# A decoder block with a hierarchical mixture of experts: adaLN rounds 2 and 3 summed on GpSimd, convolution sums in PSUM, and the router fed from the raw residual sum

## The chip, the cores and the metric

The kernel runs on one core of a Trainium2 chip. Five engines work side by side, each with its own queue and tied together by semaphores: TensorE (PE), VectorE (DVE), ScalarE (ACT), GpSimd (POOL) and SyncE (SP, which here only issues transfers). The metric is the device time of one execution in microseconds; the kernel before took 567.27 us (median of three runs, 565.52 to 567.88).

## The reference

One block over a sequence of 512 tokens of width 1024, all in float32:

```python
mod = silu(c) @ w_ada + b_ada            # 1024 -> 6 x 1024
sh1, sc1, gt1, sh2, sc2, gt2 = split(mod, 6)
h = rms_norm(x, g_mix) * (1 + sc1) + sh1
z = h @ w_in                             # 1024 -> 2048
y_conv = silu(group_layer_norm(causal_conv31(z_a * sigmoid(z_g)) + conv_b))
u, v = split(gelu(z_sgu)); y_sgu = u * (tril(w_s) @ layer_norm(v) + b_s)
x = x + gt1 * (concat(y_conv, y_sgu) @ w_out)
h = rms_norm(x, g_ffn) * (1 + sc2) + sh2
grp = argmax(h @ w_coarse + b_coarse)    # 1 of 4 groups
e0, e1 = top2((h @ w_fine + b_fine)[grp])# 2 of its 8 experts
x = x + gt2 * sum over e0, e1 of gate * (silu(h @ w_gate) * (h @ w_up)) @ w_down
out = rms_norm(x, g_final)
```

The convolution is depthwise, with 31 taps over 512 channels. There are 32 experts of hidden width 256.

## The kernel before

**Order of the work.** Every engine's program is written out by hand, in the order in which it runs; semaphores are the only ties. No planner moves anything.

**adaLN.** `w_ada` (1024 x 6144) is taken in three rounds of 2048 columns, two of the six vectors each. A round has eight units, one for every slice `k` of the contraction; a unit is a 1 MB transfer issued by SP into one of five ring buffers (L384 to L390) and four matmuls of 128x32 by 128x512 on PE (`ada`, L1129), which accumulate in bank 4. Round 1 (units 0 to 7) precedes everything. The units of rounds 2 and 3 (8 to 23) stand on PE between the projection tiles, two after each of the tiles 3, 4, 5, 6, 10, 11, 12 and 13 (`ADA_AFTER`, L66). (The code counts rounds from 0; the change's name counts from 1.) `mod_rows` on DVE (L777) adds the bias to a finished sum.

**Mixer.** The projection `h @ w_in` is sixteen tiles z0 to z15 of eight float32 matmuls each (`z_tile`, L1164): z0 to z7 give the convolution's values and gates by turns, z8 to z11 the SGU's v, z12 to z15 its u. They cycle through banks 0 to 3. Between them stand the turns of the SGU weights (after z7), their row sums (after z8), the spread of gt1 (`gt1_spread`, after z9 and z10), and the group norm of the convolution's first two channel tiles: `ln_centre(0)` after z11, `ln_variance(0)` after z12, `ln_spread_of(0, j)` after z13 and z14. Then come the SGU's mixing matmuls, `ln_centre(1)`, and `mix(t, h, half)`, the output projection of token tile t (of four), column half h, in two halves of the contraction: half 1 takes the SGU's channels, half 0 the convolution's.

**DVE in the mixer.** The convolution is 31 taps for each of four channel tiles (`conv`, L811); a tap reads the padded input `y_pad`, multiplies by a column and adds the running sum `y_cat`; both lie in SBUF. Channel tiles 0 and 1 are begun one by one (18 taps each) and finished together; 2 and 3 alternate. Between the taps stand the gates (`glu`), the SGU weights' mask, `sgu_biases`, the layer norm of v (`v_centre`, `v_variance`, `v_norm`), the reciprocals (`ln_recip`) and `ln_norm`. PE's `ln_centre(1)` waits for the last tap.

**SP in the mixer.** In order: x, adaLN units 0 to 7, the four parts of `w_in`, units 8 to 20, the eight rows of `sgu_b`, `w_out` (behind `router_packed`, five small copies on POOL), units 21 to 23, experts 0 and 1, and, as room comes free, experts 2 to 5.

**Router.** For each token tile, DVE adds the gated mix to x (`residual`, L927), ACT squares and takes the root (`norm2`, L681), DVE takes the reciprocal and writes the normed tile (L938), ACT stores it to `xn_rows`, PE turns it (`turn_xn2`), ACT and DVE write the modulated h in eight pieces of 128x128 (`h2_out`, `router_in`), and PE multiplies it by the router's weights (`route`). When all four tiles have logits, DVE works out the choice for the whole batch (L969 to L1001) up to `hot16`, the mask of chosen experts, and PE counts the places (`count`). The picks, gathers and experts follow. In the expert stage the weights go through a ring of six slots; slot 0 is reloaded when expert 0's gate and up matmuls are done (`reload`, L427).

Of the kernel before, what the change touches and what calls it, by code (L numbers as in the profile page):

```python
# [33 lines left out]
def build_block(nc, x, c, w_ada, b_ada, g_mix, w_in, conv_w, conv_b, conv_ln_g, conv_ln_b,  # L34
# [31 lines left out]
    ADA_AFTER = {3: (8, 9), 4: (10, 11), 5: (12, 13), 6: (14, 15), 10: (16, 17), 11: (18, 19), 12: (20, 21), 13: (22, 23)}  # L66
# [10 lines left out]
    with ExitStack() as ctx:  # L77
# [61 lines left out]

        xn2 = ring_at(o + 8192, 2 * D).rearrange("p (b k n) -> p b k n", b=2, k=KC)  # L140
# [18 lines left out]

        xg = work[:, 0:XG * D].rearrange("p (b k n) -> p b k n", b=XG, k=KC)  # L160
# [6 lines left out]
        coarse8 = rt(T * 8).rearrange("p (t n) -> p t n", t=T)  # L167
        top_c = rt(T * 8).rearrange("p (t n) -> p t n", t=T)
        top_ci = rt(T * 8, U32).rearrange("p (t n) -> p t n", t=T)
        c_exp = rt(T * 8).rearrange("p (t n) -> p t n", t=T)  # L170
        neg_max = rt(T)
        p_grp = rt(T)
        grp = rt(T)
        grp_hot = rt(T * G).rearrange("p (t g) -> p t g", t=T)
        fine_m = rt(T * NE).rearrange("p (t g e) -> p t g e", t=T, g=G)
        fine_s = rt(T * EG).rearrange("p (t e) -> p t e", t=T)
        top_f = rt(T * 8).rearrange("p (t n) -> p t n", t=T)
        top_fi = rt(T * 8, U32).rearrange("p (t n) -> p t n", t=T)
        gate_k = rt(2 * T).rearrange("p (k t) -> p k t", k=2)
        expert_k = rt(2 * T).rearrange("p (k t) -> p k t", k=2)  # L180
        e_diff = rt(T)
        hot0 = rt(T * NE).rearrange("p (t e) -> p t e", t=T)
        hot1 = rt(T * NE).rearrange("p (t e) -> p t e", t=T)
        place = rt(T * (NE + 1)).rearrange("p (t e) -> p t e", t=T)
        hot16 = rt(T * NE // 2, F16).rearrange("p (t e) -> p t e", t=T)
# [56 lines left out]
        mod_cols_in = [sem(f"mod_cols_in{r}") for r in range(2)]  # L242
# [34 lines left out]
        xn2_ready = sem("xn2_ready")  # L277
# [7 lines left out]
        neg_max_ready = sem("neg_max_ready")  # L285
# [94 lines left out]
        def _(sp):  # L380
# [3 lines left out]
            def ada_unit(n):  # L384
                b = n % ADA_BUFS
                old = n - ADA_BUFS
                if old >= 0:
                    sp.wait_ge(ada_used, old + 1)
                r, k = n // KC, n % KC
                sp.dma_start(ada_buf(b), ada_v[:, k, r * ROUND:(r + 1) * ROUND]).then_inc(ada_in[b], 16)  # L390
# [5 lines left out]
            for n in range(KC, 2 * KC + ADA_BUFS):  # L396
                ada_unit(n)
# [9 lines left out]
            for n in range(2 * KC + ADA_BUFS, ROUNDS * KC):  # L407
                ada_unit(n)
# [45 lines left out]
        def _(pool):  # L454
# [44 lines left out]

            pool.wait_ge(consts_in, 16 * N_CONST)  # L500
# [5 lines left out]
            copied.then_inc(router_packed, 1)  # L506

# [63 lines left out]
        def _(act):  # L571
# [32 lines left out]
            def mod_cols(r, rows, pairs):  # L604

                act.wait_ge(mod_rows_ready, r + 1)
                for q, v in pairs:
                    part = slice((q % 2) * P // 2, (q % 2) * P // 2 + P // 2)
                    act.dma_start(mod_col[part, v, :], rows[32 * q:32 * q + 1, :].rearrange(
                        "o (p k) -> o p k", k=KC)).then_inc(mod_cols_in[r - 1], 16)  # L610
# [30 lines left out]
            def ln_squares(pair):  # L641
                for j in range(2):
# [3 lines left out]
                    act.activation(ln_sq[:, j, :], ps[:, 5 + j, :], ACT.Square).then_inc(ln_squared, 1)  # L646
                    act.copy(ln_yc[:, j, :], ps[:, 5 + j, :]).then_inc(ln_copied, 1)
# [5 lines left out]
            for n in range(2 * CT, 4 * CT):  # L653
                act.wait_ge(z_done, n + 1)
                dst = v_sb[:, n - 2 * CT, :] if n < 3 * CT else y_cat[:, n - 2 * CT, :]
                act.activation(dst, ps[:, n % 4, :], ACT.Gelu_apprx_tanh).then_inc(gelu_ready, 1)
                if n == 2 * CT + 2:
                    mod_cols(1, mod1, [(q, 0) for q in (2, 3)])
                if 9 <= n < 11:
                    act.wait_ge(gt1_spread, n - 8)  # L660
                    act.copy(gt1b[:, (n - 9) * HALF:(n - 8) * HALF], ps[:, 7, :]).then_inc(gt1_ready, 1)
# [4 lines left out]
                if n == 12:  # L666
# [14 lines left out]
            def norm2(t):  # L681
                row = xn2[:, t % 2].rearrange("p k n -> p (k n)")
                act.wait_ge(x2_ready, 2 * t + 2)
                if t >= 2:
                    act.wait_ge(xn2_stored[t % 2], 16)
                    act.wait_ge(xn2_turned, t - 1)
                link(act.activation(row, x_sb[:, t, :], ACT.Square, accum_out=stat[:, 2, t:t + 1]))
                act.activation(stat[:, 3, t:t + 1], stat[:, 2, t:t + 1], ACT.Sqrt, bias=eps_col[:],
                               scale=1.0 / D).then_inc(x2_root, 1)
                act.wait_ge(xn2_ready, t + 1)  # L690
                act.dma_start(xn_rows[t * P:(t + 1) * P, :], row).then_inc(xn2_stored[t % 2], 16)

            def h2_out(t):
                act.wait_ge(xn2_turned, t + 1)
                act.wait_ge(a2_ready, 1)
                for k in range(KC // 2, KC):
                    act.activation(y_cat[:, k, t * P:(t + 1) * P], ps[:, 4 + k // 4, (k % 4) * P:(k % 4 + 1) * P],
                                   ACT.Identity, bias=mod_col[:, 0, k:k + 1], scale=a2_col[:, k:k + 1]
                                   ).then_inc(h2_act, 1)

            norm2(0)
            norm2(1)
            h2_out(0)
            norm2(2)
            h2_out(1)
            h2_out(2)
            norm2(3)
            h2_out(3)

            act.wait_ge(neg_max_ready, 1)  # L710
# [3 lines left out]
            act.wait_ge(diff_ready, 1)  # L714
            act.activation(e_diff, e_diff, ACT.Exp).then_inc(diff_exp, 1)
            act.wait_ge(gt2_spread, 1)
            act.copy(gt2_exp, ps[:, 0, :]).then_inc(gt2_ready, 1)
# [40 lines left out]
        def _(dve):  # L758
# [18 lines left out]
            def mod_rows(r, rows, bank):  # L777

                dve.wait_ge(ada_used, (r + 1) * KC)
# [31 lines left out]
            def conv(pair, first, last):  # L811

                for k in range(first, last):
                    for i in pair:
                        if k == 0:
                            dve.wait_ge(glu_ready, i + 1)
                            ins = dve.tensor_scalar(y_cat[:, i, :], y_pad[:, i, 0:S], conv_c[:, i, 0:1],
                                                    conv_c[:, i, TAPS:TAPS + 1], ALU.mult, ALU.add)
# [660 lines left out]
```

## Time and profile before

| | us |
|---|---|
| median of the three runs | 567.27 |
| the profiled execution | 563.55 |
| its span | 561.8 |
| PE busy in it | 460.2 (82%) |
| DVE busy | 235.0 (42%) |
| ACT busy | 155.3 (28%) |
| POOL busy | 84.0 (15%) |
| mean DMA rate over the span | 284 GB/s |

The profile shows one execution. A row of a timeline is a run of like instructions of one engine: start, length, engine, line, operation, output and inputs, shapes, count, and in brackets the idle time in front of it with what ended it. `ps` is PSUM; `ring`, `work` and the other names are SBUF tensors. A float32 product counts as two matmul instructions, so a z tile has x16.

### The profile page before, as it was taken

To read this page: it belongs to the slowest core of one execution; us is meant where nothing else is said; L and a number is where in the kernel's file an instruction comes from. 1 tells how busy PE (TensorE), PEld (TensorE's weight loads), DVE (VectorE), ACT (ScalarE), POOL (GpSimd) and SP (SyncE) were. 2 spreads that over 40 slices of the span, in tenths; PEclk is the share of its full clock that TensorE was granted. 3 is DMA by queue.
4 is the path that set the end of the run, shared out by engine and by line. 5 is a ranking of instruction groups with operands and counts; after the bars stand their busy time and mean duration, and the time that the engine had idled before them with its cause. 6 is when DMAs were issued, how large, how long until landed. Compare 5 with 4: busy or idle time off the path is not lost. (4 is left out here: it accounts for less than half of the span.)

```text
span 561.8 us, 7444 instructions
## 1 busy us (share of the span) xinstructions
PE 460.2 (82%) x2589; PEld 235.7 (42%) x2589; DVE 235.0 (42%) x469; ACT 155.3 (28%) x413; POOL 84.0 (15%) x109
## 2 busy tenths in 40 slices
PE   0859999999999999974689899269999998878800
PEld 0324443443335344653355455135555555445400
DVE  2120998599796425246322222112222222201147
ACT  5121000111400432223443343014443343233013
POOL 7000000000000000020322233102332323121100
PEclk9989999999999999995599899779999999889965
DMA  8999675374209971006279999989999999999365
GB/s 330 420 382 378 268 287 186 144 300 150 76 5 409 416 292 76 37 14 248 56 256 362 364 379 394 394 340 366 363 381 382 376 391 376 380 401 407 124 240 223
DMA packets 39388, 159.71 MB, mean 284 GB/s; under 512 B 7390, under 2 KB 8926, under 8 KB 28062
## 3 DMA queue, kind: packets, MB, share of 16 engines
q1 hardware_dynamic: 30688, 147.60, 68.4%
q0 software_dynamic: 5408, 8.43, 4.7%
q10 hardware_dynamic: 3230, 2.88, 1.5%
q8 instruction: 36, 0.59, 0.4%
q14 instruction: 26, 0.21, 0.1%
HBM read 154.94 MB, written 12.85 MB: 299 GB/s over the span
## 5 line engine op out<-in xcount | busy, mean ns | idle before, releaser
L1374 PE MATMUL ps<-ring,work 128*64 128x256 f32 x1056 | 130.4, 401 | 15.9 <-DMA ring<-in_w_up 10.2
L724 ACT ACTIVATE work<-ps,mod_col,a_col 128x64 f32<-128x64 f32 x264 | 81.4, 417 | 109.4 <-PE ps L1366 109.4
L1374 PEld LDWEIGHTS ps<-ring,work 128*64 128x64 f32 x1056 | 80.3, 144 | 54.0 <-issue 15.2
L1188 PE MATMUL ps<-ring 128*128 128x512 f32 x192 | 87.7, 614 | 2.8 <-DMA ring<-in_w_in 2.8
L821 DVE SCALAR_TENSOR_TENSOR work<-ring,conv_c,work 128x512 f32<-128x512 f32 x120 | 83.4, 746 | 1.2
L1032 DVE TENSOR_TENSOR work<-work,ps 128x128 f32<-128x128 f32 x33 | 9.5, 289 | 153.0 <-ACT work L730 153.0
L1386 PE MATMUL ps<-ring,work 128*64 128x512 f32 x264 | 65.0, 604 | 2.3 <-DVE work L1036 1.2
L1188 PEld LDWEIGHTS ps<-ring 128*128 128x128 f32 x192 | 36.9, 196 | 52.8 <-issue 47.6
L530 POOL DMA_INDIRECT y_rows<-work x32 | 34.4, 1074 | 152.3 <-DVE work L1041 150.0
L1277 PE MATMUL ps<-work 128*128 128x512 f32 x128 | 56.1, 594 | 0.0
L1134 PE MATMUL ps<-ring 128*32 128x512 f32 x192 | 25.2, 634 | 17.6 <-DMA ring<-in_w_ada 17.6
L1041 DVE TENSOR_TENSOR work<-ps,work 128x512 f32<-128x512 f32 x33 | 22.8, 692 | 40.0 <-PE ps L1386 40.0
L1277 PEld LDWEIGHTS ps<-work 128*128 128x128 f32 x128 | 23.9, 190 | 29.8 <-issue 29.8
L522 POOL DMA_INDIRECT work<-xn_rows,work x32 | 30.5, 954 | 36.7 <-DVE work L1028 17.2
L1366 PE MATMUL ps<-ident,work 64*128 64x64 f32 x264 | 24.4, 236 | 11.3 <-DMA work<-xn_rows,work 11.2
L1386 PEld LDWEIGHTS ps<-ring,work 128*64 128x64 f32 x264 | 20.4, 138 | 25.7 <-issue 20.1
L510 POOL CAST work<-tok_id 128x128 f16<-128x128 f32 x1 | 0.3, 331 | 189.6 <-PE ps L1277 189.6
L1185 PE MATMUL ps<-ring 128*128 128x512 f32 x64 | 28.4, 597 | 0.0
L730 ACT ACTIVATE work<-ps 128x128 f32<-128x128 f32 x33 | 9.2, 278 | 65.2 <-PE ps L1374 65.2
L1366 PEld LDWEIGHTS ps<-ident,work 64*128 64x128 f32 x264 | 20.0, 145 | 12.5 <-issue 12.0
L1023 DVE TENSOR_TENSOR work<-slot_iota,work 128x512 f16<-128x512 f32 x33 | 22.7, 690 | 5.8 <-issue 3.8
L633 ACT ACTIVATE work<-ps 128x512 f32<-128x512 f32 x4 | 2.4, 597 | 57.4 <-PE ps L1188 57.4
(178 smaller groups left out, 306.3 us busy)
## 6 DMA issues: line engine op xcount, KB each, us to landing
ring<-in_w_gate SPq DMA_DIRECT2D x32, 1024.0 KB, 18.9
ring<-in_w_up SPq DMA_DIRECT2D x32, 1024.0 KB, 23.2
ring<-in_w_down SPq DMA_DIRECT2D x32, 1024.0 KB, 20.3
ring<-in_w_ada SPq DMA_DIRECT2D x24, 1024.0 KB, 9.6
ring<-in_w_in SPq DMA_DIRECT2D x4, 2048.0 KB, 21.8
work<-in_w_out SPq DMA_DIRECT2D x1, 4096.0 KB, 13.2
ring<-y_rows SPq DMA_DIRECT2D x8, 512.0 KB, 7.2
x_sb<-in_x SPq DMA_DIRECT2D x4, 512.0 KB, 6.9
```

The lines of the kernel that those rows point to most:

```text
L522: pool.indirect_dma_start(xg[0:SLOTS, b].rearrange("p k n -> p (k n)"), None, xn_rows, bass.IndirectOffsetOnAxis(row_idx[0:SLOTS, r, 0:1], 0),
L530: pool.indirect_dma_start(y_rows, bass.IndirectOffsetOnAxis(row_idx[:, r, 1:2], 0), y_exp[:, b], None, bounds_check=4 * S - 1, oob_is_err= ...
L724: last = act.activation(dst[:, k, :], ps[:, bank, k * SLOTS:(k + 1) * SLOTS], ACT.Identity, bias=mod_col[:, 0, k:k + 1], scale=a2_col[:, k ...
L821: ins = dve.scalar_tensor_tensor(y_cat[:, i, :], y_pad[:, i, k:k + S], conv_c[:, i, k:k + 1], y_cat[:, i, :], ALU.mult, ALU.add)
L1041: dve.tensor_tensor(dst, ps[:, bank, :], gt2_exp, ALU.mult).then_inc(got, 1)
L1134: last = pe.matmul(ps[32 * q:32 * q + 32, bank, :], c_rep[:, k, :], ada_buf(n % ADA_BUFS)[:, q * HALF:(q + 1) * HALF], start=(k == 0), sto ...
L1185: last = pe.matmul(ps[:, bank, :], h_t[:, k, part], w[:, k, :], start=(k == 0), stop=(k == KC - 1))
L1188: last = pe.matmul(ps[:, bank, :], w[:, k, part], h_t[:, k, :], start=(k == 0), stop=(k == KC - 1))
L1277: last = pe.matmul(ps[:, bank, :], y_cat[:, m, t * P:(t + 1) * P], wout_sb[:, m, h * HALF:(h + 1) * HALF], start=(m == CT), stop=(m == CT ...
L1366: last = pe.transpose(ps[:, bank, k * SLOTS:(k + 1) * SLOTS], src[0:SLOTS, k, :], ident[0:SLOTS, 0:SLOTS])
L1374: last = pe.matmul(ps[SLOTS * j:SLOTS * (j + 1), bank, 0:2 * P].rearrange("p (g f) -> p g f", g=2), src[:, k, :], w[:, :, k, j * P:(j + 1) ...
L1386: last = pe.matmul(ps[SLOTS * j:SLOTS * (j + 1), bank, :], src[:, f * SLOTS:(f + 1) * SLOTS], w[:, f, j * HALF:(j + 1) * HALF], start=(f = ...
```

## The change

- `ADA_AFTER` is gone, and with it the matmuls of units 8 to 23. On POOL, `ada_sum(n)` multiplies unit n in place by its column of silu(c) and adds it to the round's first unit. PE then forms one sum a round over the partitions with a matrix of ones (`ada_total`, four matmuls): round 2's after z10 into bank 7, round 3's after z13 into bank 6, ahead of `ln_variance(0)`. The buffers follow a written list, `ADA_BUF`; SP issues units up to 19 ahead of the rows of `sgu_b` and 20 to 23 behind `w_out`. The five copies of the router's weights stand on POOL between the two rounds.
- A tap of the convolution reads its sum from a PSUM bank (4 or 5) and writes it there; the last one writes `y_cat`. From z8 on the tiles use banks 0 and 1 alone. The gt1 spreads and `ln_variance(0)`, `ln_spread_of(0, j)` move back by one or two tiles.
- The router works on the raw sum: `w_router` is scaled once by (1 + sc2) g, its product with the shift goes into the bias by a matmul (`router_bias`), PE turns x_sb itself (`turn_x2`), and the row's reciprocal root is applied to the logits.
- `xn2` is still made for the gathers, now by ACT and off the router's chain.
- The choice is made tile by tile (`route_tile`), with a count for each tile; half of the last mix stands behind `route(2)`, gt2's spread and `count(1)`.

The core of the diff:

```diff
-    ADA_AFTER = {3: (8, 9), 4: (10, 11), 5: (12, 13), 6: (14, 15), 10: (16, 17), 11: (18, 19), 12: (20, 21), 13: (22, 23)}
+    ADA_BUF = (0, 1, 2, 3, 4, 0, 1, 2, 3, 4, 0, 1, 2, 4, 0, 1, 2, 4, 0, 1, 4, 0, 1, 4)
+    LN_BANK = (2, 5)
...
-            for n in range(KC, 2 * KC + ADA_BUFS):
+            for n in range(KC, 2 * KC + 4):
                 ada_unit(n)
...
+            def ada_sum(n):
+                k, b = n % KC, ADA_BUF[n]
+                total = ada_buf(ADA_BUF[n - k])
+                pool.wait_ge(ada_in[b], 16 * ADA_BUF[:n + 1].count(b))
+                scaled = pool.tensor_scalar(ada_buf(b), ada_buf(b), c_col[:, k:k + 1], None, ALU.mult)
+                if k == 0:
+                    scaled.then_inc(ada_used, 1)
+                else:
+                    link(scaled)
+                    pool.wait_ge(ada_used, n)
+                    pool.tensor_tensor(total, total, ada_buf(b), ALU.add).then_inc(ada_used, 1)
...
-                            ins = dve.scalar_tensor_tensor(y_cat[:, i, :], y_pad[:, i, k:k + S],
-                                                           conv_c[:, i, k:k + 1], y_cat[:, i, :],
-                                                           ALU.mult, ALU.add)
+                            ins = dve.scalar_tensor_tensor(y_cat[:, i, :] if k == TAPS - 1 else ps[:, 4 + i % 2, :],
+                                                           y_pad[:, i, k:k + S], conv_c[:, i, k:k + 1],
+                                                           ps[:, 4 + i % 2, :], ALU.mult, ALU.add)
...
+            def ada_total(r, bank):
+                pe.wait_ge(ada_used, (r + 1) * KC)
+                for q in range(4):
+                    last = pe.matmul(ps[32 * q:32 * q + 32, bank, :], ones[:, 0:32],
+                                     ada_buf(ADA_BUF[r * KC])[:, q * HALF:(q + 1) * HALF], start=True, stop=True)
+                last.then_inc(ada_summed, 1)
...
+            link(dve.tensor_tensor(shifted, w_router[:], mod_col[:, 0, :].unsqueeze(2).to_broadcast([P, KC, NR]), ALU.mult))
+            link(dve.reduce_sum(w_shift, shifted.rearrange("p k n -> p n k"), AX_X))
+            dve.tensor_tensor(w_router[:], w_router[:], a2_col[:].unsqueeze(2).to_broadcast([P, KC, NR]), ALU.mult
+                              ).then_inc(a2_ready, 1)
...
+            dve.wait_ge(router_bias, 1)
+            link(dve.tensor_tensor(b_router[:], b_router[:], ps[:, 6, 0:NR], ALU.add))
             residual(0)
             residual(1)
...
+            x2_turned_in(0)
+            route_tile(0)
+            x2_turned_in(1)
             residual(2)
+            route_tile(1)
+            x2_turned_in(2)
+            route_tile(2)
             residual(3)
+            x2_turned_in(3)
+            route_tile(3)
...
+            pe.wait_ge(a2_ready, 2)
+            pe.matmul(ps[:, 6, 0:NR], ones[:], w_shift, start=True, stop=True, skip_group_check=True
+                      ).then_inc(router_bias, 1)
             mix_all(2, 0)
-            turn_xn2(0)
+            turn_x2(0)
             mix_all(2, 1)
+            pe.wait_ge(router_bias, 1)
             route(0)
-            turn_xn2(1)
+            turn_x2(1)
             mix_all(3, 0)
             route(1)
-            turn_xn2(2)
-            mix_all(3, 1)
+            count(0)
+            turn_x2(2)
+            pe.wait_ge(x2_ready, 4)
+            mix(3, 1, 1)
             route(2)
...
+            count(1)
+            mix(3, 1, 0)
+            turn_x2(3)
+            count(2)
+            route(3)
+            count(3)
```

On ACT, `square2(t)` takes the square and the root, `x2_turned_out(t)` copies half of a turned tile, and `normed2(t)` writes and stores the normed rows; for the last tile they run in this order. `route_tile` is the old batched chain for one tile, thirteen linked instructions.

## Rows read from the trace of the kernel before

**Rows 1.** Page, the span in 40 slices: busy tenths of PE.

```profile
PE   0859999999999999974689899269999998878800
```

**Rows 2.** Timeline of PE: start, length, line, count, idle time before.

```profile
37.43 30.78 PE L1188 MATMUL ps<-ring 128*128 128x512 f32 x64 [2.78 <-DMA ring<-in_w_in]
68.14 1.92 PE L1134 MATMUL ps<-ring 128*32 128x512 f32 x16
69.99 7.13 PE L1188 MATMUL ps<-ring 128*128 128x512 f32 x16
...
113.11 1.09 PE L1250 MATMUL ps<-ring,ones 128*64 128x128 f32 x16 [1.49 <-DVE ring L869]
...
183.24 3.60 PE L1277 MATMUL ps<-work 128*128 128x512 f32 x8
```

**Rows 3.** Timeline of DVE in the mixer.

```profile
86.71 0.69 DVE L806 TENSOR_TENSOR ring<-ps,work 128x512 f32<-128x512 f32 x1 [2.27 <-ACT work L633]
...
104.55 0.69 DVE L806 TENSOR_TENSOR ring<-ps,work 128x512 f32<-128x512 f32 x1 [6.55 <-ACT work L633]
...
171.49 4.06 DVE L821 SCALAR_TENSOR_TENSOR work<-ring,conv_c,work 128x512 f32<-128x512 f32 x6
178.91 0.76 DVE L912 SCALAR_TENSOR_TENSOR ps<-ps,conv_c,ring 128x512 f32<-128x512 f32 x1 [3.37 <-PE ps L1266]
```

**Rows 4.** POOL's groups by form (busy us, mean ns), and line L503 (min/median/max).

```profile
L475 POOL TENSOR_TENSOR centre<-ident,centre 128x128 f32<-128x128 f32 x1 | 0.5, 454 | 0.1
L501 POOL COPY w_router<-work 128x32 f32<-128x32 f32 x1 | 0.2, 208 | 42.2 <-DMA b_router<-in_b_fine 42.2
...
L503 POOL COPY w_router<-work x4: 236/360/729, 55.5 to 56.6; 128x64 f32<-128x64 f32 x4
```

**Rows 5.** Timelines of POOL and DVE, two places where they meet.

```profile
56.52 13.35 DVE L821 SCALAR_TENSOR_TENSOR work<-ring,conv_c,work 128x512 f32<-128x512 f32 x17
...
56.64 0.73 POOL L503 COPY w_router<-work 128x64 f32<-128x64 f32 x1
...
258.69 0.95 POOL L514 MEMSET work<- 128x1024 f32 x1 [8.00 <-PE ps L1297]
...
258.99 0.68 DVE L970 COPY work<-logits 128x16 f32<-128x16 f32 x1
```

**Rows 6.** Lines L821 and L912: duration in ns, min/median/max.

```profile
L821 DVE SCALAR_TENSOR_TENSOR work<-ring,conv_c,work x120: 739/745/753, 56.5 to 174.8; 128x512 f32<-128x512 f32 x120
...
L912 DVE SCALAR_TENSOR_TENSOR ps<-ps,conv_c,ring x4: 748/750/759, 178.9 to 183.1; 128x512 f32<-128x512 f32 x4
```

**Rows 7.** SP's timeline, and transfers with KB and us from issue to landing.

```profile
39.68 4.12 SPq L390 DMA_DIRECT2D ring<-in_w_ada  x1
...
ring<-in_w_ada SPq DMA_DIRECT2D x1, 1024.0 KB, 19.1
...
103.91 5.02 SPq L401 DMA_DIRECT2D ring<-in_sgu_b  x8
...
work<-in_w_out SPq DMA_DIRECT2D x1, 4096.0 KB, 13.2
```

**Rows 8.** Windows: busy PE, PEld, DVE, ACT, POOL, granted clock, DMA share, GB/s.

```profile
42.00:44.00 2.00, 2.00 (x4) 0.74 (x3) 0.00 (x0) 0.58 (x1) 0.00 (x0) 0.60 1.08 365
```

**Rows 9.** Timelines of PE and DVE in the routing stage.

```profile
220.00 1.04 PE L1288 MATMUL ps<-ident,ring 128*128 128x128 f32 x8
...
246.71 1.87 PE L1297 MATMUL ps<-w_router,work 128*128 128x36 f32 x16
...
251.55 1.77 PE L1288 MATMUL ps<-ident,ring 128*128 128x128 f32 x8 [2.97 <-DVE ring L938]
...
254.97 3.60 PE L1297 MATMUL ps<-w_router,work 128*128 128x36 f32 x16 [1.64 <-ACT work L697]
...
260.87 0.17 DVE L979 TENSOR_TENSOR work<-slot_iota,work 128x16 f32<-128x16 f32 x1
...
264.33 0.29 PE L1346 MATMUL ps<-work,before 128*128 128x128 f16 x1 [3.87 <-DVE work L1001]
```

More of the change, by code:

```diff
@@ L506, in _ @@
             copied.then_inc(router_packed, 1)
+            for n in range(2 * KC, ROUNDS * KC):
+                ada_sum(n)
             pool.wait_ge(mix_done, 2 * T)
@@ L645, in ln_squares @@
                         act.wait_ge(ln_normed, j + 1)
-                    act.activation(ln_sq[:, j, :], ps[:, 5 + j, :], ACT.Square).then_inc(ln_squared, 1)
-                    act.copy(ln_yc[:, j, :], ps[:, 5 + j, :]).then_inc(ln_copied, 1)
+                    bank = LN_BANK[pair] + j
+                    act.activation(ln_sq[:, j, :], ps[:, bank, :], ACT.Square).then_inc(ln_squared, 1)
+                    act.copy(ln_yc[:, j, :], ps[:, bank, :]).then_inc(ln_copied, 1)
             def ln_sqrt(pair):
@@ L685, in norm2, with x2_turned_out, normed2 @@
                     act.wait_ge(xn2_stored[t % 2], 16)
[L686 to L687 removed]
+                link(act.activation(xn2[:, t % 2].rearrange("p k n -> p (k n)"), x_sb[:, t, :], ACT.Square,
+                                    accum_out=stat[:, 2, t:t + 1]))
                 act.activation(stat[:, 3, t:t + 1], stat[:, 2, t:t + 1], ACT.Sqrt, bias=eps_col[:],
                                scale=1.0 / D).then_inc(x2_root, 1)
[L690 to L693 removed]
+            def x2_turned_out(t):
                 act.wait_ge(xn2_turned, t + 1)
[L695 to L710, printed above, removed]
+                act.copy(y_cat[:, KC // 2:KC, t * P:(t + 1) * P], ps[:, 5, :].rearrange("p (k n) -> p k n", k=KC // 2)
+                         ).then_inc(h2_act, 1)
+            def normed2(t):
+                act.wait_ge(x2_rstd, t + 1)
+                link(act.activation(xn2[:, t % 2], x_sb[:, t, :].rearrange("p (n k) -> p k n", k=KC), ACT.Copy,
+                                    scale=stat[:, 7, t:t + 1]))
+                act.dma_start(xn_rows[t * P:(t + 1) * P, :], xn2[:, t % 2].rearrange("p k n -> p (k n)")
+                              ).then_inc(xn2_stored[t % 2], 16)
+            square2(0)
+            square2(1)
+            x2_turned_out(0)
+            normed2(0)
+            x2_turned_out(1)
+            normed2(1)
+            square2(2)
+            x2_turned_out(2)
+            normed2(2)
+            square2(3)
+            x2_turned_out(3)
+            normed2(3)
+            act.wait_ge(diff_ready, T)
             for t in range(T):
@@ L961, in _ @@
-            logits_out(1)
+            route_tile(1)
+            x2_turned_in(2)
+            route_tile(2)
             residual(3)
-            logits_out(2)
-            router_in(3)
-            logits_out(3)
-            dve.wait_ge(logits_ready, T)
-            link(dve.memset(coarse8, -3.0e38))
-            link(dve.tensor_copy(coarse8[:, :, 0:G], logits[:, :, 0:G]))
-            for t in range(T):
-                last = dve.max(top_c[:, t, :], coarse8[:, t, :])
-            link(last)
@@ L995, in _ @@
-            link(last)
-            wide = slot_iota[:, 0:NE].unsqueeze(1).to_broadcast([P, T, NE])
-            for k, hot in enumerate((hot0, hot1)):
-                last = dve.tensor_tensor(hot, wide, expert_k[:, k, :].unsqueeze(2).to_broadcast([P, T, NE]),
-                                         ALU.is_equal)
-            link(last)
-            dve.tensor_tensor(hot16, hot0, hot1, ALU.add).then_inc(hot_ready, 1)
+            x2_turned_in(3)
+            route_tile(3)
+            dve.sem_inc(diff_ready, T)
```

261 lines of the change are left out of this document (126 added, 135 removed).

## The prediction

> **What bounds the kernel now.** I read the slices of the page first, then each engine's timeline, the durations, and the clock by windows. PE is full from 37 to 248 us [rows 1]: the whole mixer is a queue of matmuls. Eight of its gaps between projection tiles hold two adaLN units each, 1.92 us a pair, 1.85 from one start to the next [rows 2]. DVE is nearly as full: of its idle time before the convolution ends, 2.27 and 6.55 us wait for a gate sigmoid, hence for PE [rows 3]. A shorter PE queue thus shortens DVE's too, until one of them meets something else. From 248 to 264 us PE waits for the router's chain [rows 9]. Behind that the experts stream 3 MB of weights each, and their first reload waits for the first expert's matmuls; so a shift of the routing's end moves the end of the kernel by as much.
>
> **Part 1: adaLN on GpSimd.** Removed from PE: 16 units at 0.92, 14.8 us. Added: two sums of four matmuls, 1.9. Net -12.9, if nothing makes PE wait.
>
> Where PE would then be: z7 ends at 96.6 instead of 103.7 (four pairs less). DVE takes its third gate without the 2.27 wait and the fourth after some 1.6 instead of 6.55. It reaches the SGU weights at 105.7, so PE's wait of 1.49 before the row sums [rows 2] becomes 1.2. Five more tiles at 7.1, the weight transposes (1.0), row sums (1.1), bias spreads (1.1), ln_centre (1.9) and the first adaLN sum put z13's end at 146.3. There PE waits for round 2's sum: call its readiness T2.
>
> After T2, in PE's order: the sum 1.0, ln_variance 1.0, z14 7.1, spread 0.5, z15 7.1, spread 0.5: 17.3 behind T2 (DVE's reciprocal, v_norm and taps fit beside it). Then DVE: one norm 0.6 and six taps 4.06 [rows 3], to 21.9; ln_centre(1) on PE 1.9; beside it DVE's four SGU product pairs at 1.4, to 27.5; the last matmuls of mix(0,0,1), to T2 + 28.1. Before, that mix ended at 186.8 [rows 2]. With T2 at or below 146.3 the mixer is thus 12.4 us shorter, every us above costs one, and it breaks even at T2 = 158.7.
>
> GpSimd's price. The trace has no such op at 2048 elements. One-input copies took 208 ns at 32 elements and 236 (shortest) at 64 [rows 4]: 0.18 us fixed and 0.86 ns an element, so 1.94 us at 2048. The only two-input op took 454 ns at 128 [rows 4]; with the same 0.18, 2.14 ns an element, 4.56 us. Ends: the add no dearer per element than the copy, a unit of 4.0; or the 454 ns proportional to size above a start of 0.1, 5.7 us, and the multiply midway between copy and add, 3.2, a unit of 9. I take 1.94 + 4.56 + two gaps of 0.07 = 6.65 a unit, nearest to the rows, and keep both ends.
>
> Start: unit 8 is issued at 39.68 and lands 19.1 later [rows 7], at 58.8; this part of SP's queue is unchanged. Round 1: 2.0 + 7 x 6.65 = 48.6, to 107.4. The router copies, behind it now: 1.5, to 108.9. Round 2: 48.6, to 157.5.
>
> The port. A GpSimd copy of 0.24 us that began beside a DVE tap with two SBUF inputs took 0.73 and ended as the tap did; a DVE copy beside a memset took 0.68 instead of 0.2, and ended with it [rows 5]. So the two engines exclude each other there, both ways. With the sums in PSUM a tap has one SBUF input, and I take that as free. The two forms cost DVE the same: 745 and 750 ns [rows 6]; 120 taps, +0.6 us, and as much for the longer link of the 34 unpaired ones; ends 0 and +5, hidden by DVE's slack below. Left with two SBUF inputs in GpSimd's time are the four v_centre subtractions, 0.7 each: GpSimd +2.8. Hence **T2 = 160.3**.
>
> The Trainium skill, page "SBUF — State Buffer", section "Who interferes with whom", says more against this change: the pair is an exclusive lock held for a whole instruction, so each v_centre may also wait for all of a GpSimd add. By it DVE would lose some 2.5 us four times. Without a lock on either side T2 would be 157.5 and the result 2.8 us less. The rows above show the lock with short ops; no row here has a long one.
>
> DVE's waits for GpSimd are hidden either way: it would be at ln_recip(0) near 147.6, PE's variance comes at T2 + 2, a slack of some 14 us. If that cover were gone (fast GpSimd) they would cost at most 4 x the current op, 8 us.
>
> PE so waits from 146.3 to 160.3, and such a pause costs the clock: before z0 the same queue idled, its first 64 matmuls took 30.78 instead of 4 x 7.07 = 28.3 [rows 2], and the granted clock, at its level of 1.2 GHz, was back at 2.4 only in the slice from 42 us on [rows 8]. I add 2.5. Mixer: 160.3 - 158.7 + 2.5 = **+4.1**.
>
> Queues moved past: on SP the eight sgu_b rows (5.02 us of issue, [rows 7]) now stand behind unit 19, which waits for round 1's end, 107.4; they land about 115, DVE wants them at 112: 3 us, inside the slack. w_out waits for the router copies, is issued near 113 and takes 13.2 [rows 7]; it is read at 180. Unit 20 goes out behind it at 118, lands by 129, and GpSimd wants it at 131. Round 1's sum is wanted by PE at 121. None binds at this pace. The z tiles share two banks instead of four; a gelu is done 0.7 us after its tile, six before its bank is wanted: 0.
>
> **Part 2: the router.** Let R be the start of mix(2,0,1), formerly 220.0 - 7.0 = 213.0 [rows 9]. The new bias product waits for w_router's scaling (1.6 us of DVE, inside its wait for the first mix), but stands on PE after the last mix of tile 1, and DVE starts residual(0) only after it. mix(2,0,1) needs the first residual half: 0.3 + 0.3 + 1.45, **+2.1** us of PE idle (ends 0 and 4).
>
> From R on, before: mixes done at 33.7 (246.7), hot16 ready at 51.3 (264.3) [rows 9]. New: 4 x 7.0 of mixes, three turns at 0.9, three routes at 1.7, counts and gt2 1.3: last mix done at 37.1, 3.4 later, since route(2) and gt2 now precede it. Per-tile routing on DVE (13 linked ops at 0.21, [rows 9], 2.7 us) runs beside mixes. Behind the last mix: residual half 1.5; turn 1.1; square and sqrt on ACT run beside it, then its copy, to 40.9; route(3) 1.9 at full and 3.6 at half clock [rows 9], I take 2.8; the tile's chain 2.7, and 0.5 for the memset's lock [rows 5]: hot16 at 46.9 against 51.3. Removed there are the square, sqrt, scaling (1.43) and eight h2 ops ahead of the turn, and three quarters of the batched chain. Then hot1, row values and picks as before. Sum: -4.4 + 2.1 = **-2.3** (ends -5 and +3). The xn_rows store lands 4 us after route(3) starts; its gather waits for picks until after that: hidden.
>
> The turns now read x_sb every eighth element. The Trainium skill, same page, section "Door 1: The DMA port swizzle", says that consecutive f32 accesses should share a 16-byte line; by it each turn would cost up to another 1.0 us, four in all. No row of PE here reads with such a step, and I leave it at 0; as the other end I take a turn at half clock, 1.77 instead of 1.04 [rows 9], +3 for four.
>
> Sum: +4.1 - 2.3 = +1.8. The profiled execution took 563.55 (span 561.8 and 1.75 around it), 3.7 below the median 567.27; so 565.4 for such an execution, and a median of **569.1**.
>
> **Rivals.** A (forecast): GpSimd at 6.3 to 7 us a unit paces the mixer. Its own range is -4 to +8, 563 to 575. Chance 0.45.
>
> B: GpSimd keeps ahead. At 5.6 us a unit T2 is 145, PE never waits, no clock is lost: -12.4 - 2.3 = -14.7, **552.6**. For it: the add's slope rests on one point [rows 4]. Against it: that point, and that a unit would have to be 1.05 us cheaper. The kernel is faster by more than 2.8 us from 6.3 a unit down. Chance 0.25.
>
> C, the slower side: the multiply by a column isn't as cheap as a copy. At 3.2 us a unit is 7.9, T2 = 58.8 + 6.4 + 14 x 7.9 + 4.3 = 180.1, PE idles 34 us at z13: +23.9 - 2.3, **589**; at the upper end of 9 a unit it is 604. It is slower by more than 2.8 us from 6.75 a unit on. For it: no row shows a multiply; each 0.1 us of a unit is 1.4 us of kernel. Chance 0.25.
>
> D: PSUM sums don't free the port, so the change doesn't do what it says. GpSimd op and tap alternate: 30 ops of 97 us plus 30 taps of 0.67, T2 at 178, DVE with some 90 of its 120 taps still to do, 60 us, and its other work of 17: the convolution ends near 255 instead of 176, about +77, **644**. Against it: a tap is left with one SBUF tensor. Chance 0.05.
>
> **How the numbers follow.** About 0.5% (2.8 us) is what a measurement of this kernel can tell from no change. Faster by more: B and 0.10 of A, 0.35. Within: 0.23 of A, 0.02 of C, 0.25. Slower: 0.12 of A, 0.23 of C, 0.05 for D: 0.40. The likeliest one's own range: 563 to 575. The range for 8 in 10 takes in B and the nearer half of C: 552 to 592; both ends are the unknown price of a unit.
>
> **What would show it.** GpSimd multiplies near 1.94 and adds near 4.56; its last unit at 160; PE idle of some 14 us behind z13 ended by GpSimd; the clock low after it; mix(0,0,1) done near 191; hot16 ready 49 us behind the end of tile 1's mixes instead of 51.3; taps still 750 ns. Wrong it is if the unit isn't 6.65, if the wait stands elsewhere, or if taps lengthen or wait beside GpSimd.

## The result and the profile after

The changed kernel took **621.94 us** (median of four executions, 621.39 to 622.44) against 566.82 before, run side by side: a ratio of 1.099, 95% interval 1.096 to 1.102. The forecast was 569.1 with a range of 552 to 592, and faster or equal was given 0.60. It was wrong in size and in sign. The profiled execution's span is 620.5 us against 561.8, so 58.7 us have to be found.

The page of the changed kernel: first the two rows of busy tenths and the granted clock in 40 slices, then the groups of GpSimd's two operations and of PE's sums over the partitions (busy us, mean ns, idle time before them and its releaser).

```profile
PE   0869999623840398989925999936999997978810
...
POOL 6001999999999600000140232220322322211110
PEclk9989999958785599999966999987999998979875
...
L505 POOL TENSOR_SCALAR ring<-ring,c_col 128x2048 f32<-128x2048 f32 x16 | 87.1, 5443 | 46.4 <-DMA ring<-in_w_ada 46.4
...
L511 POOL TENSOR_TENSOR ring<-ring 128x2048 f32<-128x2048 f32 x14 | 63.2, 4512 | 1.2
...
L1163 PE MATMUL ps<-ring,ones 128*32 128x512 f32 x16 | 3.9, 1057 | 50.0 <-POOL ring L511 50.0
```

Where [rows 1] showed one unbroken block of nines, PE now has two holes, and POOL stands at nine from the fifth to the thirteenth slice. The group L505 says why: a multiply takes 5.44 us, where 1.94 was forecast. The add, 4.51, is what was forecast (4.56). Most of their time is charged to that engine by name: PE spent 50.0 us in front of L1163, all of it released by POOL. The clock's row drops to 5 in both.

PE's timeline shows the waits that make the first hole (16.42 and 11.77 us) and the second (33.58 us), and what followed (start, length, line, operation, count, idle time and releaser):

```profile
135.06 1.93 PE L1163 MATMUL ps<-ring,ones 128*32 128x512 f32 x8 [16.42 <-POOL ring L511]
...
157.18 2.07 PE L1274 MATMUL ps<-ring,ones 1*128 1x512 f32 x2 [11.77 <-DVE ring L808]
...
211.90 1.93 PE L1163 MATMUL ps<-ring,ones 128*32 128x512 f32 x8 [33.58 <-POOL ring L511]
...
242.87 1.05 PE L1238 MATMUL ps<-ring 128*32 128x512 f32 x4
...
269.25 0.31 PE L1357 MATMUL ps<-ring,ones 128*128 128x36 f32 x2
271.36 7.13 PE L1306 MATMUL ps<-work 128*128 128x512 f32 x16 [1.81 <-DVE x_sb L969]
...
317.41 0.21 PE L1333 MATMUL ps<-centre,before 128*128 128x32 f16 x1 [3.58 <-DVE centre L1000]
...
330.45 1.08 PE L1396 MATMUL ps<-ident,work 64*128 64x64 f32 x8 [8.50 <-DMA work<-xn_rows,work]
...
334.10 5.41 PE L1404 MATMUL ps<-ring,work 128*64 128x256 f32 x32 [1.32 <-ACT work L749]
```

Read as anchors, these rows divide the 58.7 us. (a) mix(0,0,1) ends at 242.9, where `ln_variance(1)` follows it (L1238, 242.87); before it ended at 186.8: **+56.1**. (b) From there to the last count, which takes hot16: 74.5 us, before 77.5: **-3.0**. (c) From that count to expert 0's first gate and up matmul (334.10): 16.7 us, before 11.3: **+5.4**. (d) From there to the end of the span 286.4, before 286.2: +0.2. The sum is 58.7.

For (c), PE's timeline at the same place in the kernel before:

```profile
271.93 1.09 PE L1366 MATMUL ps<-ident,work 64*128 64x64 f32 x8 [3.18 <-DMA work<-xn_rows,work]
...
275.58 4.75 PE L1374 MATMUL ps<-ring,work 128*64 128x256 f32 x26 [0.95 <-ACT work L724]
```

SP's timeline there:

```profile
254.30 0.33 SPq L353 DMA_DIRECT2D ring<-in_w_gate  x1
```

and SP's timeline in the changed kernel:

```profile
40.04 95.22 SPq L390 DMA_DIRECT2D ring<-in_w_ada  x12
135.31 5.02 SPq L401 DMA_DIRECT2D ring<-in_sgu_b  x8
...
316.77 0.33 SPq L354 DMA_DIRECT2D ring<-in_w_gate  x1
```

A window of 2 us of the changed kernel (busy PE, PEld, DVE, ACT, POOL, granted clock, DMA share, GB/s):

```profile
320.00:322.00 2.00, 0.73 (x12) 0.57 (x12) 2.00 (x7) 0.00 (x0) 0.69 (x1) 0.50 1.01 422
```

The load at 316.77 is expert 5's, 3 MB. SP issues it when the last row of `xn_rows` is stored. Before, that was at 254.30, ten us ahead of hot16, and the load was in before the gathers of token rows went out at 268 (from 264 to 268 us nothing was transferred). Now the stores end the routing (the last is issued at 314.02), so the load goes out 4.5 us ahead of the first gather (321.3). In the window the transfers run at 422 GB/s, with the 16 DMA engines fully taken, just where the gathers are issued. PE's wait for a gathered row is 8.50 us instead of 3.18.

DVE, last: its timeline around the layer norm of v.

```profile
142.35 1.13 DVE L882 SCALAR_TENSOR_TENSOR ring<-ps,conv_c,ring 128x128 f32<-128x128 f32 x4 [32.10 <-DMA ring<-in_sgu_b]
143.39 0.68 DVE L861 TENSOR_REDUCE ring<-ring 128x8 f32<-128x512 f32 x1
144.10 1.82 DVE L862 SCALAR_TENSOR_TENSOR ring<-ring 128x512 f32<-128x512 f32 x1
...
172.44 3.54 DVE L862 SCALAR_TENSOR_TENSOR ring<-ring 128x512 f32<-128x512 f32 x1
...
215.97 3.35 DVE L889 RECIPROCAL ring<-ring 64x512 f32<-64x512 f32 x1 [30.90 <-ACT ring L671]
```

DVE's groups by form, the taps:

```profile
L851 DVE SCALAR_TENSOR_TENSOR ps<-ring,conv_c,ps 128x512 f32<-128x512 f32 x116 | 80.6, 748 | 1.2
```

A tap costs 748 ns, as forecast, beside a GpSimd that never pauses. The centring of v (L862, two inputs in SBUF) takes 1.82 to 3.54 us instead of 0.69: it waits for GpSimd's multiply, which all four of them meet. The rows of `sgu_b` stand in SP's queue behind unit 19, which waits for a buffer of round 1; they came after 135 instead of near 115, DVE waited 32.10 us for them, and PE 11.77 us for what DVE makes next. This wait of 11.77 us costs nothing of its own: GpSimd's second sum is later still.

### The profile page after: what moved, and what is told of

It is laid out like the page before. It is cut to its first block and busy times, and to the rows that moved or that the text cites. A ratio compares the mean times of both kernels' runs of the same rounds, so it can differ in the third digit from the quotient of the medians.

```text
span 620.5 us, 7274 instructions
## 1 busy us (share of the span) xinstructions
PE 450.4 (73%) x2479; PEld 234.1 (38%) x2479; DVE 243.5 (39%) x480; ACT 160.3 (26%) x405; POOL 232.5 (37%) x139
## 5 line engine op out<-in xcount | busy, mean ns | idle before, releaser
L1404 PE MATMUL ps<-ring,work 128*64 128x256 f32 x1056 | 132.8, 407 | 15.8 <-DMA ring<-in_w_up 11.8
L505 POOL TENSOR_SCALAR ring<-ring,c_col 128x2048 f32<-128x2048 f32 x16 | 87.1, 5443 | 46.4 <-DMA ring<-in_w_ada 46.4
L1404 PEld LDWEIGHTS ps<-ring,work 128*64 128x64 f32 x1056 | 82.3, 147 | 54.2 <-issue 14.3
L549 POOL DMA_INDIRECT y_rows<-work x32 | 33.8, 1056 | 152.1 <-DVE work L1062 149.7
L851 DVE SCALAR_TENSOR_TENSOR ps<-ring,conv_c,ps 128x512 f32<-128x512 f32 x116 | 80.6, 748 | 1.2
L1416 PE MATMUL ps<-ring,work 128*64 128x512 f32 x264 | 62.8, 593 | 1.2 <-DVE work L1057 1.2
L511 POOL TENSOR_TENSOR ring<-ring 128x2048 f32<-128x2048 f32 x14 | 63.2, 4512 | 1.2
L1306 PE MATMUL ps<-work 128*128 128x512 f32 x128 | 57.4, 598 | 2.3 <-DVE x_sb L969 1.8
L1163 PE MATMUL ps<-ring,ones 128*32 128x512 f32 x16 | 3.9, 1057 | 50.0 <-POOL ring L511 50.0
L1396 PE MATMUL ps<-ident,work 64*128 64x64 f32 x264 | 24.6, 237 | 16.5 <-DMA work<-xn_rows,work 16.4
L1416 PEld LDWEIGHTS ps<-ring,work 128*64 128x64 f32 x264 | 20.1, 137 | 23.8 <-issue 17.8
```

What stands on the lines that cost most here:

```text
L505: scaled = pool.tensor_scalar(ada_buf(b), ada_buf(b), c_col[:, k:k + 1], None, ALU.mult)
L511: pool.tensor_tensor(total, total, ada_buf(b), ALU.add).then_inc(ada_used, 1)
L549: pool.indirect_dma_start(y_rows, bass.IndirectOffsetOnAxis(row_idx[:, r, 1:2], 0), y_exp[:, b], None, bounds_check=4 * S - 1, oob_is_err= ...
L851: ins = dve.scalar_tensor_tensor(y_cat[:, i, :] if k == TAPS - 1 else ps[:, 4 + i % 2, :], y_pad[:, i, k:k + S], conv_c[:, i, k:k + 1], ps ...
L1306: last = pe.matmul(ps[:, bank, :], y_cat[:, m, t * P:(t + 1) * P], wout_sb[:, m, h * HALF:(h + 1) * HALF], start=(m == CT), stop=(m == CT ...
L1396: last = pe.transpose(ps[:, bank, k * SLOTS:(k + 1) * SLOTS], src[0:SLOTS, k, :], ident[0:SLOTS, 0:SLOTS])
```

## The experiments

The theories: **F**, the length of GpSimd's multiply alone makes the mixer late; **P**, the router's half behaves as forecast, and its gain is eaten by expert 5's load; **E**, that load, ahead of the gathers, costs the 5 us. Each has a rival, below.

**Halves.** `router_only` is the kernel before with the second part of the change alone: adaLN's 16 units back on PE, convolution sums in SBUF, the old tile order.

```diff
+    ADA_AFTER = {3: (8, 9), 4: (10, 11), 5: (12, 13), 6: (14, 15), 10: (16, 17), 11: (18, 19), 12: (20, 21), 13: (22, 23)}
...
-            def ada_sum(n):
```

> The kernel with the router's half of the change alone: adaLN on PE, convolution sums in SBUF, z tiles in four banks as before. Theory P (the parts add: mixer +56.1 us from GpSimd, routing chain -3.0, first gather +5.4): +2.4 us over the kernel before, hot16 ready 3 us earlier than there and the first expert's matmuls some 2.4 later. Rival Q (the first gather's delay belongs to the late mixer, not to the router): the chain's gain stays, -3.0.

Measured: 567.29 us, ratio 1.002, interval 0.999 to 1.005. Span 566.1, and PE's wait for the gathers:

```profile
276.67 1.08 PE L1363 MATMUL ps<-ident,work 64*128 64x64 f32 x8 [8.15 <-DMA work<-xn_rows,work]
```

Expert 0 starts 16.4 us behind the last count (263.97 to 280.32): the long gather wait comes with the router's half, and with no slow GpSimd near. P's +2.4 us (ratio 1.004) lies inside the interval, Q's -3.0 (0.995) outside. The chain's own gain can't be read in this one execution: two of its mixes took 8.83 and 5.36 us instead of 7.13 and 3.66, in stretches with a granted clock of 0.86 and 0.76. The trace of `router_late5`, below, shows it.

`adaln_only` is the first part alone, with the old router.

```diff
-            x2_turned_in(0)
-            route_tile(0)
...
+            turn_xn2(0)
```

> The kernel with the mixer's half alone: adaLN rounds 2 and 3 on GpSimd, convolution sums in PSUM, the old router. Theory P: the mixer's +56.1 us and nothing else, some 623 us; mix(0,0,1) done at 242.9 as with the whole change. Rival Q: +56 and the gather's +5.4, 628.

Measured: 620.26 us, ratio 1.095, interval 1.090 to 1.099.

```profile
211.63 1.94 PE L1179 MATMUL ps<-ring,ones 128*32 128x512 f32 x8 [34.00 <-POOL ring L524]
...
328.82 1.08 PE L1411 MATMUL ps<-ident,work 64*128 64x64 f32 x8 [3.35 <-DMA work<-xn_rows,work]
```

All of the loss is in this half: PE's hole is the same 34 us, and the gather wait is the short one, as in the kernel before. The time lies 3 us under P's 623; Q's 628 falls.

**The multiply left out.** `no_multiply` is the whole change without GpSimd's sixteen multiplies (adaLN's rounds 2 and 3 are then plain sums of w_ada's rows); the fourteen adds and all transfers stay.

```diff
-                scaled = pool.tensor_scalar(ada_buf(b), ada_buf(b), c_col[:, k:k + 1], None, ALU.mult)
```

> The whole change without GpSimd's 16 multiplies by the column of silu(c) (left out altogether: the sums are of unscaled units). Theory M (the multiply at 5.44 us is the whole error of the unit's price): a unit costs 4.58, the last is done near 126, PE never waits behind z13, T2 + 28.1 falls back to 174.5 for mix(0,0,1); with -3.0 and +5.4 behind it the time is 10 us under the kernel before, near 557. Rival L (the port: adds beside DVE also hold things up): v_centre waits and DVE reaches the end of the convolution late, 560 to 567.

Measured: 558.93 us, ratio 0.987, interval 0.983 to 0.990.

```profile
144.56 1.07 PE L1161 MATMUL ps<-ring,ones 128*32 128x512 f32 x8
...
174.13 1.05 PE L1236 MATMUL ps<-ring 128*32 128x512 f32 x4
```

There is no idle time before the second sum, and mix(0,0,1) ends at 174.2, 12.6 us earlier than before: the gain of part 1 exists when GpSimd keeps ahead. That its size agrees with the forecast's -12.4 is luck in part: z13 ended 1.7 us earlier than forecast (144.6, not 146.3), and from there to the end of mix(0,0,1) it took 29.6 us, not 28.1. The time lies between M's 557 and L's 560. Two centrings of v did wait (4.15 and 2.51 us instead of 0.69), and the mixer's end doesn't show it. The expert stage of this run can't be compared, since other data route otherwise (1024 matmuls of experts instead of 1056).

**A faster form.** `pool_product` writes the same multiply as a product of two inputs, the second being the column broadcast along the row.

```diff
-                scaled = pool.tensor_scalar(ada_buf(b), ada_buf(b), c_col[:, k:k + 1], None, ALU.mult)
+                scaled = pool.tensor_tensor(ada_buf(b), ada_buf(b), c_col[:, k:k + 1].to_broadcast([P, 2048]), ALU.mult)
```

> The whole change, with GpSimd's sixteen multiplies written as two-input products with the column broadcast along the row: 3.60 us by the bench instead of 5.44. Theory F (the length of the multiply, and nothing else of GpSimd's part, sets the loss): 16 x 1.84 = 29.4 us less. Round 3's sum is wanted by PE at 211.9 - 29.4 = 182.5, mix(0,0,1) ends near 213.5 instead of 242.9, and expert 5's load still stands ahead of the gathers; 621.9 - 29.4 = 592.5 us. Rival H (the pace is set by something beside the ops: units that arrive late, or DVE's taps, which a two-input product locks out more than a one-input multiply did): the gain is less than 20 us, above 602, and either units of GpSimd wait for the DMA or taps are above 0.80 us.

Measured: 596.6 us (592.11 to 600.18), ratio 1.053, interval 1.046 to 1.060. PE's timeline:

```profile
183.36 1.94 PE L1163 MATMUL ps<-ring,ones 128*32 128x512 f32 x8 [19.71 <-POOL ring L511]
```

GpSimd's multiplies, as a group:

```profile
L505 POOL TENSOR_TENSOR ring<-ring,c_col 128x2048 f32<-128x2048 f32 x16 | 59.3, 3712 | 45.9 <-DMA ring<-in_w_ada 45.9
```

The sum is wanted at 183.4 against 182.5 expected. The multiplies got 27.8 us shorter (87.1 to 59.3), the sum came 28.5 us earlier, and the time fell by 25.3: F holds with 0, 3.7 and 5.44 us a multiply alike. Neither sign of H is there: taps take 748 ns, and GpSimd waits for a transfer only ahead of its first unit. The median is 4.1 us above the expectation. The profiled execution is the slowest of the four (600.18); in it two mixes of the router stage took 3.4 us longer than in the changed kernel (in stretches with a granted clock of 0.91 and 0.93, there 1.00 and 0.99), and the expert stage 3.1.

The last of the four centrings of v, on DVE, with the GpSimd operations beside it:

```profile
156.81 2.12 DVE L862 SCALAR_TENSOR_TENSOR ring<-ring 128x512 f32<-128x512 f32 x1
...
153.85 4.52 POOL L511 TENSOR_TENSOR ring<-ring 128x2048 f32<-128x2048 f32 x1
158.32 4.06 POOL L505 TENSOR_TENSOR ring<-ring,c_col 128x2048 f32<-128x2048 f32 x1
```

The centring waits for the add that is running (to 158.37) and ends at 158.93; the product that has begun meanwhile takes 4.06 us instead of 3.60. All four centrings meet an add in this way, and each time the product behind it is a long one. The other twelve products take 3.60.

**The operations by themselves.** `pool_bench` runs GpSimd's operations one after the other, with nothing else on the chip.

> Only GpSimd's operations by themselves, each behind the one before, with the other engines idle; the block's computation is left out and zeros are stored. Theory F (the multiply by a column has a slope of its own, 2.6 ns an element, whatever stands beside it): some 0.5 us at 128 elements, 1.5 at 512, 5.4 at 2048; a number in place of the column, or another tile as output, changes little. Rival G (it was slow only beside DVE and the transfers): 1.9 us at 2048, as a copy. The add is 4.5 either way; the same multiply written as two-input product with a broadcast column 4.5.

GpSimd's timeline:

```profile
6.51 0.61 POOL L63 TENSOR_SCALAR a<-a,col 128x128 f32<-128x128 f32 x1
7.21 1.56 POOL L64 TENSOR_SCALAR a<-a,col 128x512 f32<-128x512 f32 x1
...
11.80 5.44 POOL L66 TENSOR_SCALAR a<-a,col 128x2048 f32<-128x2048 f32 x1
...
22.86 5.36 POOL L68 TENSOR_SCALAR a<-a 128x2048 f32<-128x2048 f32 x1
...
29.31 1.89 POOL L71 COPY d<-a 128x2048 f32<-128x2048 f32 x1
...
33.16 4.49 POOL L74 TENSOR_TENSOR a<-a,b 128x2048 f32<-128x2048 f32 x1
37.73 3.60 POOL L75 TENSOR_TENSOR a<-a,col 128x2048 f32<-128x2048 f32 x1
```

The same multiply on ACT:

```profile
78.18 2.00 ACT L82 ACTIVATE a<-a,col 128x2048 f32<-128x2048 f32 x1 [76.17 <-POOLq L77]
```

The multiply takes 5.44 us alone, so nothing in the kernel lengthened it. The copy's 1.89 confirms the line that the forecast drew through the copies (1.94). What failed is the step from a copy to a multiply: with a column or with a fixed number (5.36), it costs 2.9 times a copy and more than an add of two tiles. The broadcast form was expected at 4.5 and took 3.60. ACT needs 2.00.

**The convolution's sums.** `conv_sbuf` is the whole change with the taps' sums back in SBUF.

```diff
-                            ins = dve.scalar_tensor_tensor(y_cat[:, i, :] if k == TAPS - 1 else ps[:, 4 + i % 2, :],
+                            ins = dve.scalar_tensor_tensor(y_cat[:, i, :],
...
-                                                           ps[:, 4 + i % 2, :], ALU.mult, ALU.add)
+                                                           y_cat[:, i, :], ALU.mult, ALU.add)
```

> The whole change with the convolution's sums back in SBUF, so that every tap again has two SBUF inputs while GpSimd works. Theory K (the two exclude each other for whole operations): one tap to each of GpSimd's 30 operations until they end, near 232 us; some 80 taps are left for after it and the kernel takes 60 to 80 us more than the changed one, about 690. Rival N (short collisions only): taps a little longer, under 640.

Measured: 664.8 us (one execution), span 663.1. DVE's timeline:

```profile
91.79 47.26 DVE L851 SCALAR_TENSOR_TENSOR work<-ring,conv_c,work 128x512 f32<-128x512 f32 x17
```

and its taps as a group:

```profile
L851 DVE SCALAR_TENSOR_TENSOR work<-ring,conv_c,work 128x512 f32<-128x512 f32 x120 | 191.6, 1645 | 1.2
```

Seventeen taps take 47.3 us instead of 13.35 [rows 5], 2.8 us each. Beside one multiply and one add of GpSimd some four go by: one waits for the add (4.87 us), one waits in the multiply (4.09), and two follow at their own length, both begun before the multiply ends. This is the slowest stretch; the sixty taps up to 183 us average 2.1. So the sums in PSUM do what they are for, worth 43 us here by one execution, and rival D of the forecast, which gave them no effect, falls. Neither size expected of this run was hit.

**Expert 5 behind the gathers.** `expert5_late` is the whole change with one wait more on SP, ahead of expert 5's load.

```diff
+            sp.wait_ge(gathered[3], 16)
             load_expert(sp, 5)
```

> The whole change, but SP issues expert 5's 3 MB only once the fourth gather has landed. Theory E (the gathers stand behind these 3 MB on the DMA engines): the first gather lands some 3.7 us after its issue, the first turn starts 5.4 earlier, 616.5 us. Rival S (the late store of the last normed tile, or the store's slower write on ACT, holds the gather): unchanged, 622.

Measured: 618.97 us, ratio 1.095, interval 1.090 to 1.099, against 1.099 for the change: 3.0 us less by the medians, where E expected 5.4. The profiled execution, the fastest of the four, has a span of 615.2, 5.3 less. The two intervals overlap, so the traces have to carry this one:

```profile
325.03 1.08 PE L1397 MATMUL ps<-ident,work 64*128 64x64 f32 x8 [3.12 <-DMA work<-xn_rows,work]
```

The gather wait is back at 3.12 us from 8.50, with nothing else altered. `router_late5` puts the same wait into `router_only`:

> The kernel with the router's half alone and expert 5's load behind the fourth gather. Theory P (chain -3.0 and nothing behind it): 3 us under the kernel before, ratio 0.995. Rival T (the reload of the ring, not the first expert, sets the expert stage, and the late expert 5 costs what it gave): ratio 1.000.

Measured: 562.67 us, ratio 0.9955, interval 0.993 to 0.998: faster than the kernel before, and clear of `router_only` (1.002). PE's timeline, where mix(0,0,1) ends and at the last count:

```profile
186.66 1.05 PE L1206 MATMUL ps<-ring 128*32 128x512 f32 x4
...
261.22 0.21 PE L1301 MATMUL ps<-centre,before 128*128 128x32 f16 x1 [3.59 <-DVE centre L976]
```

The chain takes 74.6 us against 77.5 before. Hence P: the router's half is worth some 3 us, and it spent them on the collision.

**A version that gains.** `act_scale` puts the sixteen multiplies on ACT, between the sigmoids and gelus of the tiles, leaves GpSimd the fourteen adds, and keeps expert 5 late.

```diff
+            SCALE_AFTER = {0: (8, 9, 10), 1: (11, 12, 13), 2: (14, 15, 16), 3: (17, 18), 8: (19,),
+                           10: (20, 21), 11: (22, 23)}
...
+                    act.activation(ada_buf(b), ada_buf(b), ACT.Copy, scale=c_col[:, n % KC:n % KC + 1]
+                                   ).then_inc(ada_scaled, 1)
```

> The whole change, with the 16 multiplies on ACT, between its sigmoids and gelus, GpSimd keeping the 14 adds; and expert 5's load behind the fourth gather. Theory M (only the unit's price was wrong): GpSimd's last add near 144 us, PE hardly waits, mixer 12 us shorter, routing 3: 551 us, 2.6% faster than the kernel before. Rival L (with the cover gone, each v_centre waits for an add, 2 to 3 us four times): 556 to 560.

Measured: 554.39 us, ratio 0.980, interval 0.977 to 0.983. PE's timeline:

```profile
147.52 1.06 PE L1177 MATMUL ps<-ring,ones 128*32 128x512 f32 x8
...
177.08 1.05 PE L1252 MATMUL ps<-ring 128*32 128x512 f32 x4
```

ACT's multiplies, as a group:

```profile
L656 ACT ACTIVATE ring<-ring,c_col 128x2048 f32<-128x2048 f32 x16 | 31.5, 2000 | 7.7 <-DMA ring<-in_w_ada 7.7
```

PE meets the second sum without a wait and the mixer ends 9.7 us earlier than before (177.1). The time is neither M's 551 nor L's 556 to 560. L's waits are not the reason: only one of the four centrings of v waits (4.52 us, the others 0.69). The mixer misses its 12 us because PE waits 2.59 us ahead of the row sums instead of 1.45, and the next two tiles take 15.70 us instead of 14.00, with a granted clock of 0.66 from 105 to 110 us. In the profiled execution (555.8) the routing gained 1.2 us instead of 3, as one mix took 5.36 us instead of 3.66 (granted clock 0.76), and the expert stage took 2.7 longer than before, at a granted clock of 0.88 against 0.91. What lowered the clock there is open. `act_scale_early5` takes expert 5's wait out again:

> act_scale (554.4 us) without the wait that keeps expert 5's load behind the gathers. Theory E: the load stands ahead of the gathers as in the change, gathers land some 4 us later, and expert 0's matmuls start 4 to 5 us later behind the mask of chosen experts: 558.5 to 559.5. Rival S (the order of the load matters only where SP runs late): within 1 us of act_scale.

Measured: 557.6 us, ratio 0.985, interval 0.980 to 0.991; gather wait 7.85 instead of 3.39, and expert 0 starts 16.1 us behind the last count instead of 11.6. The medians differ by 3.2 us, a little less than E's 4 to 5 and more than S's 1. The ratios' intervals overlap, so the size rests on the two traces.

## Why the prediction was wrong, step by step

**The multiply's price failed.** The term "one-input copies ... so 1.94 us at 2048" priced the multiply by a column as a copy; it measured 5.44. Over sixteen units that is 56.0 us, more than the whole of the 52 by which the mixer was missed; smaller terms, below, took 4 off. Its upper end, 3.2, was chosen "midway between copy and add", which assumed without a row that an operation with one tile as input can't be dearer than one with two; so the range fell with the value. The Trainium skill, page "GPSIMD Engine Reference", section "Engine selection", says as a rule of thumb that GpSimd's one-input operations run at roughly line rate; that agrees with the copy (1.89) and not with the multiply by a column or number (5.44 and 5.36): here the measurement decides.

**The add's price held**: 4.56 forecast, 4.51 measured, although its slope rested on one point. The Trainium skill, page "GPSIMD Engine Reference", section "Elementwise — side-by-side cycle accounting", gives 4.50 us for this add; the trace agrees.

**The frame around the price held.** Start 58.8 (59.3). A unit of 5.44 + 4.51 and 0.07 of gap is 10.0 us. GpSimd's locks, put at +2.8, didn't occur: its operations have one length, and it was DVE that waited. T2 by the forecast's own sum with the measured lengths: 59.3 + 16 x 5.44 + 14 x 4.51 + 1.5 for the copies + 16 x 0.07 = 212.1; it was 211.9. From T2 to the end of mix(0,0,1) the forecast had 28.1, plus 2.5 for the clock: 242.5, measured 242.9. Here two errors cancel: without a pause that stretch takes 29.6 us (`no_multiply`), so the clock cost about 1.4 of the 31.0. Rival C was thus the true course, though its price of 3.2, and 589 us with it, was far too low as well; its rule "each 0.1 us of a unit is 1.4 us of kernel" gives 569.1 + 33.5 x 1.4 = 616 at a unit of 10.0, and expert 5's load, below, most of the rest.

**The waits behind GpSimd.** The forecast put DVE's wait for the `sgu_b` rows at 3 us, inside its slack, "at this pace". The pace was another: 32 us of DVE idle, covered again by PE's wait for the second sum. In `act_scale`, where GpSimd has only adds, PE finds no wait there.

**The lock on v's centring** was named, with 2.5 us a time: 1.1 to 2.9 measured. The Trainium skill, page "SBUF — State Buffer", section "Who interferes with whom", says that the lock is held for a whole instruction. For adds the traces agree: in `pool_product` each centring ends some 0.55 us behind the add that it met. For the multiply by a column they do not. GpSimd's timeline in the changed kernel, for the last centring (172.44 to 175.98):

```profile
171.72 5.45 POOL L505 TENSOR_SCALAR ring<-ring,c_col 128x2048 f32<-128x2048 f32 x1
```

The centring ends 1.2 us before the multiply does, 4.26 us behind its start; the other three do the same. So DVE gets in while the multiply is still running, and here the measurement decides. DVE's slack hid the waits, as forecast.

**The router's chain held.** The wait for the bias and the first residual: 2.1 forecast, 2.11 from the start of the bias product (269.25) to R. Hot16 46.9 us behind R forecast, 46.0 measured; the whole step -2.3 forecast, -3.0 measured. The turn reading every eighth element takes 1.04 to 1.16 us for eight matmuls, against 1.04 to 1.07 at full clock before [rows 9], a difference of at most 0.1. The Trainium skill, page "SBUF — State Buffer", section "Door 1: The DMA port swizzle", says that each access that crosses to a new line of 16 bytes pays a penalty. The forecast's estimate from it was up to another 1.0 us a turn. The trace shows a part of it where it costs little: the turn's weight loads, which run beside the matmuls, took 192 ns each (L1318, median) instead of 141 (L1288 before).

**Expert 5's load was not considered**, a transfer missed. The last step was "hot1, row values and picks as before", and the gather's wait for the stored rows was called hidden. The text followed the `xn_rows` store to its gather and not to SP, which waits for that store too. Cost: 5.4 us.

In sum, from the 565.4 forecast for a profiled execution: + 56.0 (multiply) - 0.7 (adds) - 2.8 - 1.1 (locks on GpSimd and second gaps, which weren't there) + 0.5 (start) + 5.4 (expert 5) - 0.7 (router) = 622.0; the profiled execution took 622.25. The forecast's further lift of 3.7 us to the median had no counterpart after, where the profiled execution lies 0.3 above its median.

## What to carry to other kernels

Before work is moved to an engine, price each operation in its own form: a copy is no model for a multiply, and where no row has the form the upper end belongs above its dearest relative in the trace, multiplied by the count (here 3.5 us became 56), with the break-even beside it (by the forecast's own 1.8 us of loss at 6.65 and 1.4 us for each 0.1, some 6.5 us a unit). When a store moves later, list everyone who waits for it, on other queues too: a bulk load set free at the wrong moment takes the DMA engines from the small gathers on the path, and one wait on its queue gave back 3 to 5 us.

## What the runs showed of the hardware that was not expected

On GpSimd, 128 x 2048 float32: copy 1.89 us, memset 1.80, two-input add 4.49, multiply by a column 5.44, by a fixed number 5.36, the same product with the column broadcast as a second input 3.60. ACT: 2.00. The multiply by a column lets a waiting DVE operation in 1.2 us before its own end, the add only at its end. Four of the sixteen broadcast products in the kernel took 4.05 instead of 3.60: the four that begin while a centring of v, late by such a wait, still runs. ACT's pass that writes the normed rows in the new router, reading every eighth element, takes 2.15 us for 128 x 1024, where its square of the same tile takes 1.06; whether the reading or the writing costs it was not taken apart. It stands off the router's chain.

PE's long wait lowered the clock no further than the shorter one: after 16.42 and after 33.58 us alike the four sums took 1.93 us, against 1.07 when PE comes without a wait (`no_multiply`), and the granted clock from 180 to 212 us was 0.51, the level of 1.2 GHz.
